# Two additions moved to GpSimd at the end of a two-layer backbone, and VectorE's order changed between the layers

## The diff under test

In layer 1 (`l == 1`), tiles 0 and 1: the addition to `x` is done by GpSimd, after its gathers, once VectorE has multiplied by the gate. In layer 0: VectorE's `modulated` for tile 0 stands right behind tile 0's `norm_rows`, ahead of tile 1's `combine`; before, it stood behind tile 1's `combine`. Tiles 1 and 2 keep their order.

```diff
         LAST_BANKS = (3, 5)
+        ADDED_BY_POOL = ((1, 0), (1, 1))
...
                             .then_inc(sem(f"combined{t}"), 16)
+                for t in range(TILES):
+                    if (l, t) in ADDED_BY_POOL:
+                        pool.wait_ge(*when("gated", l, t))
+                        nc.gpsimd.tensor_tensor(xv[:, t, :], xv[:, t, :], yg[:, t, :], ALU.add).then_inc(*tick("pool", "x_moe", l, t))
...
                 stt(y0, y1, gatek[:, 3 + t:4 + t], y0, ALU.mult, ALU.add)
+                if (l, t) in ADDED_BY_POOL:
+                    tt(y0, y0, gatev[:, 0 if t == 0 else 1, 1, :], ALU.mult, "gated", l, t)
+                    return
                 tt(y0, y0, gatev[:, 0 if t == 0 else 1, 1, :], ALU.mult)
                 tt(xv[:, t, :], xv[:, t, :], y0, ALU.add, "x_moe", l, t)
...
                     if l == 0:
-                        if t:
-                            modulated(1, 0, (t - 1,))
+                        if t == 2:
+                            modulated(1, 0, (1,))
                         norm_rows(1, 0, t, t)
+                        if t == 0:
+                            modulated(1, 0, (0,))
```

## The program it belongs to

```python
for li in range(DEPTH):                      # DEPTH = 2
    mod = (jax.nn.silu(cond) @ w_mod[li] + b_mod[li])[:, None, :]
    sh1, sc1, g1, sh2, sc2, g2 = jnp.split(mod, 6, axis=-1)
    h = rms_norm(x, norm_g[li, 0]) * (1.0 + sc1) + sh1
    ...                                      # mixer: scans (layer 0), attention (layer 1)
    x = x + g1 * mix.astype(x.dtype)
    h = rms_norm(x, norm_g[li, 1]) * (1.0 + sc2) + sh2
    x = x + g2 * moe(h, moe_w_router, moe_b_router, moe_w_gate[li], moe_w_up[li], moe_w_down[li])
```

## Baseline

| | |
|---|---|
| median of 3 runs | 1418.8 us (1416.78 to 1423.65) |
| the profiled execution | 1421.97 us, span 1420.2 us |
| PE busy | 1262.5 us (89%) |
| DVE busy | 530.2 us (37%) |
| ACT busy | 337.9 us (24%) |
| POOL busy | 163.4 us (12%) |
| chain that ended last | PE 70%, DMA 19%, DVE 6%, ACT 3%, issue 2% |

### Its profile

One profiled execution on the slowest core, in us unless ns is written; L12 is line 12 of the kernel. 1 busy time (PEld: TensorE's weight loads), 2 busy tenths in 40 slices (PEclk: granted clock), 3 DMA queues, 4 the chain that ended last, 5 costly groups with the idle time before them and its releaser, 6 DMA issues.

```text
span 1420.2 us, 38011 instructions
## 1 busy us (share of the span) xinstructions
PE 1262.5 (89%) x16528; PEld 873.1 (61%) x16528; DVE 530.2 (37%) x1139; ACT 337.9 (24%) x677; POOL 163.4 (12%) x222
## 2 busy tenths in 40 slices
PE   5889999989998899999999849987799899999982
PEld 1438854468887656787777524445564678877751
DVE  1325554135556665311111143546675351111113
ACT  2323321143332223100000032423562310000001
POOL 2004320013433000000000021020000000000001
PEclk9999999999999999999999959998899899999996
DMA  9841148460111129999999973126254379999995
GB/s 393 342 178 63 63 171 270 160 218 35 63 63 63 62 106 374 337 379 394 405 411 416 403 294 115 60 76 236 102 198 178 148 260 378 394 406 404 413 423 192
DMA packets 39811, 342.35 MB, mean 241 GB/s; under 512 B 6314, under 2 KB 9338, under 8 KB 21632
## 3 DMA queue, kind: packets, MB, share of 16 engines
q1 hardware_dynamic: 22752, 302.11, 53.4%
q0 software_dynamic: 7104, 19.57, 4.2%
q10 hardware_dynamic: 9824, 18.75, 4.1%
HBM read 322.30 MB, written 21.45 MB: 242 GB/s over the span
## 4 chain that ended last, share of the span: by engine, by line
PE 70%; DMA 19%; DVE 6%; ACT 3%; issue 2%; POOL 0%; ACTq 0%; SPq 0%; DVEq 0%; POOLq 0%
PE PB L754 64%; DMA ring<-in_w_moe 12%; PE PB L757 6%; DMA arena<-in_w_moe 4%; DVE arena L2142 2%; DMA ring<-in_w_mix 2%; ACT arena L1652 1%; DMA ring<-in_w_mod 1%; DMA arena<-expert_out,rows_i 1%; DVE small L2155 1%; DVE arena L2149 1%; ACT ring L1652 1%; DVE x L2142 0%; DVE arena L2146 0%; DMA expert_out<-arena 0%
## 5 line engine op out<-in xcount | busy, mean ns | idle before, releaser
L754 PE MATMUL PB<-arena 64*64 64x64 f32 (+6 forms) x9476 | 456.5, 290 | 31.0 <-ACT arena L1652 11.0
L754 PEld LDWEIGHTS PB<-arena 64*64 64x64 f32 (+3 forms) x9476 | 361.6, 129 | 123.7 <-issue 39.8
L754 PE MATMUL PB<-ring,hT 128*128 128x512 f32 (+1 forms) x720 | 318.0, 597 | 10.3 <-DMA ring<-in_w_mix 5.7
L754 PEld LDWEIGHTS PB<-ring,hT 128*128 128x128 f32 x720 | 138.8, 196 | 173.9 <-issue 165.4
L754 PE MATMUL PB<-ring,arena 128*32 128x256 f32 (+2 forms) x3520 | 203.8, 386 | 16.4 <-DMA ring<-in_w_moe 16.2
L754 PEld LDWEIGHTS PB<-ring,arena 128*32 128x32 f32 x3520 | 163.6, 111 | 52.4 <-issue 29.2
L1652 ACT ACTIVATE arena<-PB 128x256 f32<-128x256 f32 (+3 forms) x209 | 102.5, 490 | 291.5 <-PE PB L754 248.3
L757 PE MATMUL PB<-cst,arena 128*128 128x128 f32 (+2 forms) x734 | 105.3, 285 | 40.2 <-DVE arena L2142 15.6
L757 PEld LDWEIGHTS PB<-cst,arena 128*128 128x128 f32 (+2 forms) x734 | 82.7, 149 | 79.5 <-issue 43.2
L2575 DVE TENSOR_TENSOR arena<-arena,PB 128x256 f32<-128x256 f32 (+1 forms) x32 | 15.1, 471 | 266.3 <-PE PB L754 148.8
L2142 DVE TENSOR_TENSOR arena<-arena,PB 128x256 f32<-128x256 f32 (+1 forms) x128 | 59.2, 463 | 69.3 <-PE PB L754 65.0
(11 more groups left out here) (161 smaller groups left out, 887.4 us busy)
## 6 DMA issues: line engine op xcount, KB each, us to landing
arena<-in_w_moe SPq DMA_DIRECT2D x48, 2048.0 KB
ring<-in_w_moe SPq DMA_DIRECT2D x44, 2048.0 KB
ring<-in_w_mod SPq DMA_DIRECT2D x23, 2048.0 KB, 8.6
ring<-in_w_mix SPq DMA_DIRECT2D x22, 2048.0 KB, 8.6
expert_out<-arena ACTq DMA_DIRECT2D x36, 128.0 KB
arena<-in_w_moe SPq DMA_DIRECT2D x8, 512.0 KB, 14.0
expert_out<-gate ACTq DMA_DIRECT2D x1, 3456.0 KB, 22.2
expert_out<-arena ACTq DMA_DIRECT2D x12, 288.0 KB
```

Of the source, the lines that this page charges most:

```text
L754: return nc.tensor.matmul(out, lhsT, rhs, start=start, stop=stop, **k)
```

## Forecast, written ahead of the run

Both changed stretches were taken to end in serial chains of small steps, not matmuls. Gains of 2.3 us at the end and 1.1 us in the middle, 3.4 us off 1418.8, gave 1415.4 us, range 1411.5 to 1419.5.

## Timing with the edit

New time over old: 1.0041, so close to no change.

The changed kernel took 1424.85 us (median of 11 runs, 1420.11 to 1427.82) against 1416.98 us of the kernel before (median of 11, 1411.81 to 1423.65). The ratio is 1.0041, 95% interval 1.0026 to 1.0056: slower by 5.8 us, with 3.7 and 7.9 us as the interval's ends. The profiled execution took 1423.9 us, its span is 1422.0 us.

The account below looks back on a forecast made before the run.

Parts of the forecast that it names:

- VectorE ends 2.3 us earlier: Last layer's end: two 1.26 us additions leave VectorE for GpSimd, less a quarter-microsecond wait for ScalarE; gain 2.3 us.
- such a disturbance: At the end, VectorE and GpSimd disturbing each other; claimed able to take back only the 2.3 us and little more.
- the stretch between the layers gains 1.1 us: Before layer 1's projection: PE starts 1.5 us earlier on tile 0's turned rows, 0.4 us given back; gain 1.1 us.
- tile 1's turned rows: In layer 1's projection: forecast near 853.0 us, while PE wants them at 852.6; 0.4 us given back.
- The strongest way to end slower: Middle: later tile 1 leaves a hole keeping PE's clock at 0.50; 16 slower matmul instructions cost 6.7 us, giving 1422 us.

## Review

### Why the prediction was wrong

The forecast was 1415.4 us, 3.4 us faster than 1418.8 us; measured was 5.8 us slower (1424.85 against 1416.98 us medians, ratio 1.0041, 1.0026 to 1.0056; the medians differ by 7.9 us).

The main cause of the outcome lies in the last 20 us, and it is two waits that moving the additions to GpSimd created: VectorE is held up beside GpSimd's additions, and GpSimd's own program ends late. With that half of the change alone the kernel was 3.4 us slower (ratio 1.0024, 1.0004 to 1.0044), and the time from ScalarE's first scaling after the last gathers to the end of the span, the tail, grew from 15.70 to 19.07 us, as in both traces of the whole change.

1. **That VectorE ends 2.3 us earlier, because two additions leave it, failed.** The step took VectorE's other instructions at the length they have when GpSimd is idle. While GpSimd added (2.34 us for 128x1024), VectorE's scalar_tensor_tensor, which reads two operands from on-chip memory (SBUF), took 2.78 and 3.46 us instead of 1.28 us, and ended 1.08 us after GpSimd did. With memsets in place of GpSimd's additions, which only write, it took 1.28 us. So VectorE ended 1.84 us later and not 2.3 us earlier. The Trainium skill, page "SBUF — State Buffer", section "Who interferes with whom", says that a VectorE instruction with two inputs in SBUF contends with a GpSimd instruction that reads SBUF and not with one that only writes, and that one of them blocks fully; the traces here agree with both halves of it. The term was too large besides: in the kernel with memsets, where nothing held VectorE up, its end came 1.65 us earlier. There it waited for ScalarE's scaled rows of tiles 1 and 2, done 4.41 and 7.12 us behind ScalarE's first scaling; the trace of before, from which the term was taken, had them at 4.05 and 6.57 us, and even there tile 1's came 0.3 us after the forecast let VectorE start on it.

2. **The trace of before already had the sign.** In layer 0 VectorE's tensor_tensor of 128x512 takes 0.69 us alone. Two engines' rows from the timeline of the kernel before:

```profile
138.34 2.14 DVE L2142 TENSOR_TENSOR arena<-arena 128x512 f32<-128x512 f32 x2
138.45 1.48 POOL L607 TENSOR_TENSOR arena<-arena,small 128x512 f32<-128x512 f32 x1 [3.27 <-DVE arena L2142]
...
143.03 1.04 POOL L607 TENSOR_TENSOR arena<-arena,small 128x512 f32<-128x512 f32 x1 [3.10 <-DVE arena L2142]
```

   Two of them took 2.14 us instead of 1.4: the first was under way when GpSimd began, the second (1.42 us) waited for it. GpSimd's was held up too, by the first: it took 1.48 us, and 1.04 us at 143.03 us, with VectorE idle nearly all that time. The prediction allowed for such a disturbance but said that it "could only take back the 2.3 us and little more". It took back 4.1 us.

3. **The end of GpSimd's own program was left out of the forecast.** Every engine's program closes with a DRAIN, and in the changed kernel GpSimd's was the last to end (18.84 us of the tail's 19.07). In every kernel with a changed ending GpSimd's closing DRAIN ended 7.93 us after GpSimd's last instruction (five kernels, three kinds of last instruction: addition, 128x1024 memset, one-column memset). Before, GpSimd's last gather was issued 12.6 us ahead of VectorE's end, and the DRAIN was over at 9.31 us of 15.70. The change put an addition 3.6 us ahead of VectorE's end, and the DRAIN ended 1.5 us behind the point at which the last store's landing had been waited for. Adding only a 0.10 us memset at the end of GpSimd's program moved the end by 5.3 us in the trace (timed: ratio 1.0025, 1.0004 to 1.0045). Even without the held-up VectorE moving them would not have paid: with memsets, VectorE ended 1.65 us earlier than before and the tail was still 2.3 us longer. With one of the two additions on GpSimd, whose DRAIN then ended 2.3 us ahead of the store, the drain cost nothing and the tail was 0.9 us longer, for VectorE's wait alone (timed: ratio 0.9983, 0.9961 to 1.0005).

4. **That the stretch between the layers gains 1.1 us, because VectorE writes tile 0's turned rows before tile 1's combination, rested on one execution.** The mechanism was right: PE began the projection 1.36 us earlier, and then waited for tile 1's turned rows, which came where forecast (24.65 us behind the layer's first scaling). What was wrong is the yardstick. The trace of before was one in which the clock rose late and PE's first ten instructions took 7.60 us; in three of the four other traces of the old order they took 6.04 to 6.17 us. PE then began tile 1's products 24.25 to 24.38 us behind the layer's first scaling, earlier than the new order's. With VectorE's new order alone, and no addition moved, the ratio was 1.0000 (0.9980 to 1.0021).

5. **What stays open.** The tail explains 3.4 us. The whole change was measured at 5.8 us and, again on another occasion, 6.4 us (1.0024 to 1.0065). The 2 to 3 us left were found in neither half: the two moved additions alone cost 3.4 us, the new order alone 0, each uncertain by almost 3 us, and 3.4 us lies just below the first interval of the whole change (3.7 to 7.9 us) and at the lower edge of the second. In layer 1, where all the kernels have the same code, single traces differ by up to 7 us. The four long ones, the kernel before and the changed kernel among them, have a stretch near 960 us with TensorE's clock granted at half (1.2 of 2.4 GHz) that lasted 13.7 us; in the four short ones, one with the new order among them, it lasted 6.8 us. Whether the rest is real, and where it lies, was not settled.

The strongest way to end slower that was named, PE's clock held low by a hole in the middle, did not happen: the clock rose 3.9 to 4.5 us after the projection's start in the three traces of the new order, 3.1 to 6.2 us in the five of the old, and it stayed up through PE's wait of 0.9 to 1.2 us for tile 1's rows.

### What to carry to other kernels

Before work is moved to GpSimd, look in the trace for VectorE instructions with two on-chip operands that run beside it, and charge GpSimd's remaining time to them: here 1.23 us were taken from VectorE and the 2.34 us that GpSimd needed held up the next instruction. Treat GpSimd's program end as a chain of its own: in these traces its DRAIN ended 7.93 us behind its last addition or memset, and what of that reached past the last store's end was added to the span. A gain read from one trace, beside a rise of the clock above all, should be measured from several traces before it goes into a sum.

### What the runs showed of the hardware

- GpSimd's closing DRAIN ended 7.93 us after its last instruction, to the hundredth, in six traces of five kernels with an addition or a memset last; where an indirect DMA was last it was 9.1 and 9.2 us (two traces). The DRAINs that close the other engines' programs took 0.02 us or less.
- Under a GpSimd addition a VectorE scalar_tensor_tensor over 128x1024 took GpSimd's remaining time plus 1.08 us (seven cases in four traces: 2.78 to 3.46 us in all, alone 1.28 us), even when VectorE's record began 0.04 us ahead of GpSimd's. In layer 0, where a VectorE tensor_tensor with two on-chip operands had begun 0.11 us ahead, it kept its 0.69 us and GpSimd's product waited (1.48 us, otherwise 1.04 us).
- GpSimd's float32 addition over 128x1024 took 2.34 us, its memset 0.95 us.
